# Gate rows in three parts, and the sums of the late adaLN tiles as a tree on VectorE

### Which function is being tuned?

```python
c_act = jax.nn.silu(c)
mod = c_act @ w_ada[l] + b_ada[l]                       # 2048 -> 3 * 2048
shift, scale, gate = jnp.split(mod, 3, axis=-1)
h = rms_norm(x, norm1_w[l]) * (1.0 + scale) + shift
proj = h @ w_in[l] + b_in[l]
(q, k, v, o, z_a, i_pre, f_pre, u, b_gate, c_gate, z_b, g_a, g_b) = split(proj)
h_a = mlstm_chunkwise(q, k, v, i_pre, f_pre)            # needs log_sigmoid(f_pre), its running sum, a running max
...
h_b = b_gate * causal_depthwise_conv(c_gate * u, conv_w[l])
y_b = (h_b * jax.nn.silu(z_b)) @ w_proj_b[l]
merged = jax.nn.sigmoid(g_a) * y_a + jax.nn.sigmoid(g_b) * y_b
x = x + gate * (merged @ w_out[l])                      # the only use of gate
```

### What was edited?

The three parts of `first_gates` become functions of their own, called at j = 1, 4 and 5 between the preparation of tile b and that of tile zb. The 16 sums move from GpSimd's program into VectorE's preparation of tiles, at the tile's own turn, so VectorE waits there for the weights to land. They count on the semaphore `split` like the splits of other tiles.

```diff
-SPLIT_NO = [n - sum(PLAIN[:n]) - sum(SUMMED[:n]) for n in range(NT + 1)]
-SUM_NO = [sum(SUMMED[:n]) for n in range(NT + 1)]
+SPLIT_NO = [n - sum(PLAIN[:n]) for n in range(NT + 1)]
+ROUND_NO = [SPLIT_NO[n] - sum(SUMMED[:n]) for n in range(NT + 1)]
...
@@ TensorE, summed_tile
-                pe.wait_ge(weights_summed, SUM_NO[n] + 1)
+                pe.wait_ge(split, SPLIT_NO[n] + 1)
                 mm(banks[n % BANKS][:, 0:1], w_sum[n % HI], ones[:, 0:1], start=True, stop=True).then_inc(tile_done, 1)
...
@@ VectorE, prepare
                 for m in tiles_to_split(split_to[0], n):
                     join(m - HI)
                     s = SLOT[m]
-                    if PLAIN[m] or SUMMED[m]:
+                    if PLAIN[m]:
                         split_to[0] = m + 1
                         continue
-                    dve.wait_ge(rounded, SPLIT_NO[m] + 1)
+                    if SUMMED[m]:
+
+                        dve.wait_ge(landed[s], 16 * (USE[m] + 1))
+                        dve.wait_ge(tile_done, m - HI + 1)
+                        link(v.tensor_tensor(raw[s], raw[s], cact[:, :].unsqueeze(2).broadcast_to([P, KT, P]), ALU.mult))
+                        for half in (8, 4, 2):
+                            link(v.tensor_tensor(raw[s][:, 0:half, :], raw[s][:, 0:half, :], raw[s][:, half:2 * half, :],
+                                                 ALU.add))
+                        v.tensor_tensor(w_sum[m % HI], raw[s][:, 0, :], raw[s][:, 1, :], ALU.add).then_inc(split, 1)
+                        split_to[0] = m + 1
+                        continue
+                    dve.wait_ge(rounded, ROUND_NO[m] + 1)
...
@@ VectorE, gate rows
-            def first_gates():
+            def gate_sizes():
 
                 dve.wait_ge(gates_mm, 2)
                 v.tensor_scalar(I, banks[4][0:8, 0:T], gbias[:, 0:1], None, ALU.add)
                 link(v.tensor_scalar(F_, banks[5][0:8, 0:T], gbias[:, 1:2], None, ALU.add))
                 v.scalar_tensor_tensor(out=AB, in0=F_, scalar=-1.0, in1=F_, op0=ALU.mult, op1=ALU.max).then_inc(gates_abs, 1)
+
+            def gate_sums():
+
                 dve.wait_ge(gates_log, 1)
                 ... (five operations)
+
+            def gate_maxima():
+
                 ... (three operations, then_inc(gates_rows, 1))
...
                 prepare(NO["b", j])
+                if j == 1:
+                    gate_sizes()
+                elif j == 4:
+                    gate_sums()
+                elif j == 5:
+                    gate_maxima()
                 prepare(NO["zb", j])
                 if j < KT - LATE_ADA:
                     prepare(NO["ada", 32 + j])
                     second_part(j)
-                if j == 1:
-                    first_gates()
...
@@ GpSimd
-            def sum_of_weights(i):
...
-            for i in range(KT - LATE_ADA):
-                sum_of_weights(2 * KT + i)
...
-            for i in range(KT - LATE_ADA, KT):
-                sum_of_weights(2 * KT + i)
```

More of the change, by code:

```diff
@@ L354, in build @@
         landed = [sem(f"slot{s}_landed") for s in range(RAW + EXTRA)]
-        rounded, split = sem("rounded"), sem("split")
+        rounded, split, curved = sem("rounded"), sem("split"), sem("curved")
         rows_ready, folded = sem("rows_ready"), sem("folded")
         tile_done, tile_evac, joined = sem("tile_done"), sem("tile_evac"), sem("joined")
-        weights_summed, curved = sem("weights_summed"), sem("curved")
         x_in, params_in, consts, masks_done = sem("x_in"), sem("params_in"), sem("consts"), sem("masks_done")
```

### What did one profiled run look like?

One profiled execution on the slowest core, in us unless ns is written; L12 is line 12 of the kernel. 1 busy time (PEld: TensorE's weight loads), 2 busy tenths in 40 slices (PEclk: granted clock), 3 DMA queues, 4 the chain that ended last, 5 costly groups with the idle time before them and its releaser, 6 DMA issues.

```text
span 2091.1 us, 28753 instructions; the slowest of 8 cores (2074.7 to 2091.1 us)
## 1 busy us (share of the span) xinstructions
PE 1812.8 (87%) x12198; PEld 1582.1 (76%) x12198; DVE 1409.1 (67%) x1534; ACT 943.3 (45%) x1192; POOL 332.5 (16%) x193
## 2 busy tenths in 40 slices
PE   6997999999999999999999999978999878884002
PEld 5776888888888888888888888857898878883000
DVE  3666789866555566666657776677576676768786
ACT  4543444344444455555554444555656464640010
POOL 3024444500000000000002330000000000006772
PEclk9998999999999999999999999989999999897556
DMA  9974666655555554454545667523344256699998
GB/s 307 315 260 158 221 232 231 223 208 185 189 182 184 179 175 168 161 171 169 168 170 187 224 217 234 192 105 142 126 157 162 101 204 220 220 316 328 336 344 276
DMA packets 60576, 436.20 MB, mean 209 GB/s; under 512 B 6944, under 2 KB 7584, under 8 KB 7840
## 3 DMA queue, kind: packets, MB, share of 16 engines
q1 hardware_dynamic: 50256, 364.40, 51.1%
q0 software_dynamic: 9216, 67.11, 9.5%
q10 hardware_dynamic: 976, 2.85, 0.5%
HBM read 434.07 MB, written 0.26 MB: 208 GB/s over the span
## 4 chain that ended last, share of the span: by engine, by line
PE 72%; DVE 10%; DMA 7%; ACT 4%; POOL 4%; issue 3%; SPq 0%; POOLq 0%; ACTq 0%; DVEq 0%
PE bank L519 39%; PE bank L523 20%; POOL slots L2055 3%; DVE w_lo L1390 3%; ACT w_hi L921 2%; DMA slabs<-in_peer_v,slabs 2%; PE bank L528 2%; DMA slots<-in_peer_u,slabs 2%; PE bank L515 1%; PE bank L527 1%; POOL slabs L2055 1%; DMA slots<-in_w_ada 1%; PE bank L786 1%; PE bank L522 1%; DMA slabs<-in_peer_u,slabs 1%
## 5 line engine op out<-in xcount | busy, mean ns | idle before, releaser
L519 PE MATMUL bank<-h_pair,w_hi 128*128 128x512 f32 x2880 | 1036.1, 403 | 28.3 <-DVE w_lo L1390 17.5
L1390 DVE TENSOR_TENSOR w_lo<-slots,w_hi 128x2048 fp32r<-128x2048 f32 x295 | 704.5, 2392 | 292.5 <-ACT w_hi L921 290.6
L523 PE MATMUL bank<-h_pair,w_lo 128*128 128x256 f32 x3008 | 846.6, 281 | 0.0
L519 PEld LDWEIGHTS bank<-h_pair,w_hi 128*128 128x128 f32 x2880 | 545.9, 190 | 165.2 <-issue 27.5
L921 ACT ACTIVATE w_hi<-slots 128x2048 fp32r<-128x2048 f32 x295 | 563.2, 1909 | 31.4 <-DMA slots<-in_w_ada 18.1
L523 PEld LDWEIGHTS bank<-h_pair,w_lo 128*128 128x128 f32 x3008 | 572.9, 190 | 0.3
L930 ACT ACTIVATE slabs<-bank,par 128x256 f32<-128x256 f32 x144 | 68.3, 474 | 377.0 <-PE bank L523 376.8
L2025 POOL TENSOR_TENSOR slabs<-slabs,masks 128x256 f32<-128x256 f32 x16 | 11.6, 734 | 1101.5 <-ACT slabs L1112 649.6
L519 PE MATMUL bank<-branch_pair,w_hi 128*128 128x512 f32 x512 | 182.0, 398 | 0.0
L1379 DVE TENSOR_TENSOR slabs<-slabs,bank 128x256 f32<-128x256 f32 x188 | 78.7, 418 | 148.1 <-ACT slabs L930 147.5
L891 PE MATMUL bank<-masks,ones 128*128 128x512 f32 x20 | 11.3, 704 | 165.0 <-DVE slabs L1969 165.0
(11 more groups left out here) (383 smaller groups left out, 2259.7 us busy)
## 6 DMA issues: line engine op xcount, KB each, us to landing
slots<-in_w_in SPq DMA_DIRECT2D x216, 1024.0 KB, 5.9
slots<-in_w_ada SPq DMA_DIRECT2D x48, 1024.0 KB, 8.0
slots<-in_w_out SPq DMA_DIRECT2D x26, 1024.0 KB, 6.7
slots<-in_w_pb SPq DMA_DIRECT2D x16, 1024.0 KB, 6.0
slots<-in_w_pa SPq DMA_DIRECT2D x16, 1024.0 KB, 6.2
slots<-in_w_query SPq DMA_DIRECT2D x10, 1024.0 KB, 16.9
slabs<-in_w_out SPq DMA_DIRECT2D x6, 1024.0 KB, 7.9
slabs<-in_w_query SPq DMA_DIRECT2D x6, 1024.0 KB, 16.4
```

The costliest lines, as they stand in the source:

```text
L519: mm(bank.rearrange("p (a t) -> p a t", a=2), wh, both[:, :, k, :], start=first, stop=False)
L523: ins = mm(bank[:, 0:T], wl, hi[:, k, :], start=False, stop=last)
L1390: v.tensor_tensor(w_lo[s][:, :, :], raw[s], w_hi[m % HI][:, :, :].bitcast(F32), ALU.subtract).then_inc(split, 1)
```

### What were the times without the change?

| | before |
|---|---|
| median of 3 runs | 2094.65 us (2093.41 to 2121.91) |
| profiled execution, time | 2093.17 us |
| its span on the slowest core | 2091.1 us |
| span of the eight cores | 2074.7 to 2091.1 us |
| TensorE matmul busy | 1812.8 us (87%) |
| VectorE busy | 1409.1 us (67%) |
| ScalarE busy | 943.3 us (45%) |
| GpSimd busy | 332.5 us (16%) |

### What was predicted before the run?

TensorE was taken to set the pace in the convolution stage, so only its stops count. Gain 13.5 us, less 4 for returning stops and 1 for late sums, is 8.5 us: 2094.65 becomes 2086 us, range 2079 to 2094.

### Faster or slower?

The edit saved 0.51% of the run time.

The changed kernel takes 2086.98 us against 2095.09 us before, medians of 22 runs each; the ratio is 0.9949, with a 95% interval of 0.9933 to 0.9964. That is 8.1 us by the medians and 10.7 us by the ratio, a small gain well clear of the noise. In some executions the cores of a die show a lower granted clock and the time is longer; the medians here are over all executions and the ratios leave these out, and of the last experiment only two were free of it, so it has no ratio and those two times are given. The profiled execution took 2086.31 us, with a span of 2084.5 us on its slowest core.

A forecast was written before the change was run, and what follows sets the result against it.

The forecast's parts named there:

- What the stop was worth: Convolution stage: moving the logarithm wait to j = 4 and cutting the gate rows in three gives back 13.5 us.
- the clock of 0.58 behind it: After TensorE's 10.5 us stop, the lowered clock over 7.04 busy us loses about 3 us more.
- What the trees cost: Weight sums on VectorE: estimated 4.9 us each against 6.7 us a round lost to GpSimd, so its load does not rise.
- What comes back: Gate parts before the next u split at j = 1, 4, 5: some 1.3, 2.6, 1.5 us; about 4 us of stops.
- The 1 us allowed for the four late trees: The late four sums moved to VectorE, where it is less loaded: 1 us allowed as cost.
- The rival with the largest price: Sums on VectorE hold back the next u split 1.5 us each, 16 times: 24 us, kernel 2110 us; no separate chance.

The follow-up runs named there:

- the last experiment: Kernel before, with gate parts at j = 1, 12 and 13 and the sums still on GpSimd: 2083.93 and 2084.14 us.

### Why was the prediction right?

**Main cause.** VectorE made the gate rows in one piece ahead of a weight split, and TensorE stood still for 10.5 us, then ran slowly. With the rows cut into three, and the sums left on GpSimd, the kernel had a ratio of 0.995 (0.9936 to 0.9964) to the kernel before, and the whole change had 0.9949 (0.9933 to 0.9964). The two ratios come from two chips, so they are the same to about 3 us and no closer. The conv stage shortened from 358.4 to 350.1 us, 8.3 us, about as much as the whole kernel by its medians (8.1 us); it was 352.3 us in a second profile of the changed kernel, and 352.2 us with the rows cut alone.

**What the stop was worth.** The prediction gave 10.5 us for the stop and about 3 us for the clock of 0.58 behind it, 13.5 us. With the second and third part put at j = 12 and 13, where no sum follows and VectorE has room, the kernel took 2082.17 us against 2094.69 us, 12.5 us less, and the stage 346.3 us, 12.1 us less, with 0.8 us of stop still in both. So the stop was worth about 13 us, and 13.5 us was right within the 2 us to which such lengths repeat.

**What the trees cost.** The prediction held that they would not raise VectorE's load: 4.9 us a tree, worked out from two durations, against 6.7 us a round that GpSimd took from it. Measured: 5.0 us a tree, and 83.10 busy us per 100 instead of 88.71. The 6.7 us were somewhat too many, as the window taken for rounds without sums, 460 to 560 us, lies mostly behind the convolution stage. Inside it, in the changed kernel's rounds without sums, VectorE is busy for more (core 7, 430 to 490 us; busy time of PE, PEld, DVE, ACT and POOL, then clock, DMA share and GB/s):

```profile
430.00:490.00 60.00, 60.00 (x348) 52.46 (x347) 38.25 (x45) 26.00 (x25) 0.00 (x0) 1.00 0.56 192
```

That is 64 us per 100, and GpSimd's share by it 25 us per 100, or an estimated 5.7 us a round, still more than a tree. TensorE had no stop in the twelve rounds other than at the gate parts. The Trainium skill states the mechanism ("SBUF — State Buffer", section "SBUF: two separate sides"): VectorE and GpSimd share a pair of ports, as an exclusive lock held for a whole instruction, also between a VectorE operation with two SBUF inputs and a GpSimd operation that reads SBUF. The trace agrees: an 8x256 operation of VectorE with two SBUF inputs took 2.71 us, and ended 0.3 us after the GpSimd operation it met, and such an operation took 0.41 us where GpSimd was idle.

**What comes back.** Three operations at j = 1, five at j = 4 and three at j = 5, ahead of a split with no slack, were to cost about 4 us. The stops were 0.8, 2.3 and 0.9 us, 4.0 together. This term left something out: the clock can fall behind a short stop too. The granted clock on core 7 around the stop at j = 4 (window, us, busy PE, clock, DMA share, GB/s; the clock is a mean over the window, the standstill included):

```profile
250.00:260.00 10.00, 7.75 (x37) 0.83 0.54 210
254.00:256.00 2.00, 2.00 (x7) 0.50 0.99 414
260.00:270.00 10.00, 10.00 (x59) 1.00 0.57 211
```

The round with this stop took 26.5 us, and the rounds with a sum and no gate part 22.6 us on this core: 3.9 us more, of which the stop is 2.3 and the lower clock 1.6. In this execution the clock fell on five of the eight cores, in a second profile of the same kernel on seven; behind the stops of 0.8 to 1.1 us it stayed at 1.00 on all. Moving two of the three parts away from the trees took 4 us off the kernel and 6 us off the stage, where their stops alone were 3.2 us.

**Where it was off.** The 1 us allowed for the four late trees did not appear: the four trees start at 1126.76 to 1228.55 us on core 7, and TensorE waited for nothing there between 1085 and 1290 us. That and the missing clock cost nearly cancel: with 13 us for the stop the sum is 13 - 4 - 1.6 = 7.4 us, near the measured 8.1 us and the predicted 8.5 us. That the number came so close is in part this luck.

**What it did not see.** It named the slowing of the gate operations by GpSimd, but gave it no price, and treated the trees as a cost to be made good. They are also a gain of their own: with the trees alone, and the gate rows in one piece as before, the stop fell from 10.5 to 4.9 us and the ratio was 0.9974 (0.9953 to 0.9995). Without GpSimd's sum beside them the gate rows took 7.4 us and not 13.0 us. The sum of the prediction is not hurt by it, since the parts remove the whole stop in any case. So the halves overlap: of 10.5 us of stop the trees alone leave 4.9 us, the parts alone 3.8 to 6.3 us, and both together 3.7 to 4.2 us. The ratios (gains of 2.6 and 5.0 per mille alone, 5.1 together) fit that, but their intervals are too wide to show it.

**The way to the other side.** The rival with the largest price was that the trees hold back the next split by 1.5 us each, for 2110 us. It did not come: their 5.0 us stand where VectorE lost about the same time to GpSimd: at j = 4, with the gate rows cut in both, it took from the convolution's first operation over the five gate operations to the split of the next u tile 10.5 us with GpSimd's sum and 10.0 us with the tree.

### What carries over to other kernels?

When one engine prepares work for the one that sets the pace, small operations that nobody needs soon should not stand in one piece ahead of a preparation that is needed at once; cut them, and put the pieces into rounds where the engine shows idle time before its next wait (here worth another 4 us). A wait on a third engine belongs where its answer has long been there (here VectorE stood idle for 2.2 us in it; what that wait is worth by itself was not measured). Work moved from GpSimd to VectorE can be free when both read SBUF at the same time: compare VectorE's busy share in rounds with and without GpSimd's work, before counting the moved work as an addition. Two repairs that each shorten the same stop overlap, and runs with one of them alone show it.

### What did the runs show of the hardware?

- GpSimd's operations stretch VectorE's far beyond the small ones: with the gate rows cut and the sums on GpSimd, single splits of 128x2048 took 5.58 and 5.23 us, 2.29 us otherwise. Mean duration of the splits over the kernel fell from 2392 to 2291 ns with the whole change.
- A stop of TensorE of 2.0 to 2.3 us was followed by a lower granted clock on five of eight cores in one execution and on seven in another, on core 7 down to 0.50 between 254 and 256 us; on the other cores it stayed at 1.00. Behind stops of 0.8 to 1.1 us it stayed at 1.00 on all. In the window of 10 us that holds the end of the stop of 10.5 us it was 0.58.
- Cores differ in pace with the same work at a granted clock of 1.00. In the last rounds of the stage, which hold no sum, a round took 22.19 us on some cores and 22.61 us on others, in one execution and in both kernels: of the kernel before two cores ran at the faster pace (1 and 6), of the changed kernel four (0, 1, 6 and 7), and none in its second profile. The cause was not tried. It is 1.9% of such a round, and over several rounds as large as effects that a change is to show, so a stage is better compared over all cores than on one.
